# An expert kernel whose gate and up weights lie side by side in SBUF instead of one after the other

**Profiler page.** One profiled execution on the slowest core, in us unless ns is written; L12 is line 12 of the kernel. 1 busy time (PEld: TensorE's weight loads), 2 busy tenths in 40 slices (PEclk: granted clock), 3 DMA queues, 4 the chain that ended last, 5 costly groups with the idle time before them and its releaser, 6 DMA issues. The chain is left out here.

```text
span 626.5 us, 6560 instructions
## 1 busy us (share of the span) xinstructions
PE 510.4 (81%) x2320; PEld 297.6 (48%) x2320; DVE 230.2 (37%) x519; ACT 142.8 (23%) x267; POOL 79.2 (13%) x129
## 2 busy tenths in 40 slices
PE   2899999999999996999944995969695959699700
PEld 2788888547888862454543332323232323233200
DVE  1373112295778756523372111111111102011158
ACT  6301025731343644221110010100000000001223
POOL 4100000010022102000002011111111020301114
PEclk9999999999999998999965997979798988979955
DMA  8503030313055152900085899999999999969373
GB/s 280 192 1 135 0 135 0 135 37 136 0 159 187 38 196 60 404 21 33 33 343 199 337 423 420 419 420 420 421 418 421 404 419 400 422 255 361 120 293 136
DMA packets 33150, 144.62 MB, mean 231 GB/s; under 512 B 6489, under 2 KB 6661, under 8 KB 20320
## 3 DMA queue, kind: packets, MB, share of 16 engines
q1 hardware_dynamic: 22264, 100.57, 40.7%
q10 hardware_dynamic: 3888, 28.31, 11.0%
q0 software_dynamic: 6976, 15.44, 7.4%
HBM read 137.49 MB, written 15.10 MB: 244 GB/s over the span
## 5 line engine op out<-in xcount | busy, mean ns | idle before, releaser
L1389 PE MATMUL ps<-XNT,WC 128*128 128x260 f32 x640 | 143.3, 383 | 1.2 <-PE ps L1389 0.6
L1389 PEld LDWEIGHTS ps<-XNT,WC 128*128 128x128 f32 x640 | 120.7, 190 | 22.9 <-issue 4.0
L1628 PE MATMUL ps<-WC,XRC 128*64 128x512 f32 x128 | 65.3, 669 | 3.8 <-DMA GY<-in_exp_w 3.8
L1628 PE MATMUL ps<-GY,XRC 128*64 128x512 f32 x128 | 65.3, 669 | 0.0
L1550 PE MATMUL ps<-WC,GY 128*128 128x512 f32 x128 | 58.8, 612 | 2.6 <-DVE GY L1183 2.1
L1628 PE MATMUL ps<-SLOT,XRC 128*64 128x512 f32 x240 | 58.6, 612 | 2.7 <-DMA SLOT<-in_exp_w 2.6
L1616 PE MATMUL ps<-IDENT,T 128*128 128x128 f32 x128 | 24.0, 348 | 42.5 <-DMA T<-xn_rows,GIDX 41.1
L1293 DVE TENSOR_TENSOR XRC<-ps,XRC 128x256 f32<-128x256 f32 x16 | 6.8, 424 | 117.5 <-ACT XRC L809 117.5
L809 ACT ACTIVATE XRC<-ps 128x256 f32<-128x256 f32 x16 | 6.1, 383 | 176.0 <-PE ps L1628 176.0
L1288 DVE TENSOR_TENSOR XRC<-ps,G 128x512 f32<-128x512 f32 x32 | 20.6, 685 | 59.0 <-PE ps L1616 59.0
L608 POOL DMA_INDIRECT expert_rows<-T,SIDX x16 | 16.1, 1008 | 204.2 <-ACT T L823 191.3
(11 more groups left out here) (273 smaller groups left out, 594.6 us busy)
## 6 DMA issues: line engine op xcount, KB each, us to landing
SLOT<-in_exp_w SPq DMA_DIRECT2D x32, 1024.0 KB, 18.6
WC<-in_exp_w SPq DMA_DIRECT2D x18, 1024.0 KB, 8.7
GY<-in_exp_w SPq DMA_DIRECT2D x16, 1024.0 KB, 16.9
WC<-in_exp_w ACTq DMA_DIRECT2D x14, 1024.0 KB, 10.1
SLOT<-in_exp_w ACTq DMA_DIRECT2D x13, 1024.0 KB, 10.1
WC<-in_w_in SPq DMA_DIRECT2D x6, 2048.0 KB, 8.8
WC<-in_w_out SPq DMA_DIRECT2D x2, 2048.0 KB, 8.1
X<-in_x_prompt SPq DMA_DIRECT2D x4, 512.0 KB, 5.6
```

The costliest lines, as they stand in the source:

```text
L1389: ins = pe.matmul(ps[:, 0:HALF], WC[:, j % 2, k, m * P:(m + 1) * P], XNT[:, k, hf * HALF:(hf + 1) * HALF], start=(k == 0), stop=(k == KD - 1))
L1628: ins = pe.matmul(PS[2 + p][at:at + CAP, :].rearrange("t (h f) -> t h f", h=2), XGT[p][:, k, at:at + CAP], weights[two][0][:, :, k, :], st ...
```

**Starting point.**

| | before |
|---|---|
| time, median of 3 | 627.13 us (626.24 to 628.34) |
| the profiled execution: its time, its span | 628.34 us, 626.5 us |
| TensorE matmul busy | 510.4 us (81%) |
| VectorE, ScalarE, GpSimd busy | 37%, 23%, 13% |
| mean granted clock of TensorE | 0.908 |
| DMA packets, bytes | 33150, 144.62 MB |
| SP queue (q1): packets, MB, share of 16 engines | 22264, 100.57, 40.7% |
| ACT queue (q10): the same | 3888, 28.31, 11.0% |

**Computes.**

```python
D_MODEL, D_EXPERT, N_EXPERTS = 1024, 256, 32        # each token goes to 2 experts

def _hier_moe(xn, wg, bg, we, be, w1, w3, w2):
    ...                                              # gates: the weights of 2 of 32 experts per token
    h = jax.nn.silu(jnp.einsum('td,edf->tef', xt, w1)) * jnp.einsum('td,edf->tef', xt, w3)
    h = h * gates[:, :, None].astype(h.dtype)
    y = jnp.einsum('tef,efd->td', h, w2)
```

**Change tried.** w1 and w3 of an expert no longer lie one behind the other in a partition (`h k f`). For each `k` the 256 columns of w1 are followed by the 256 of w3, so that the matmul reads one stretch of 512. Each of the two DMAs writes eight pieces of 256 elements per partition, 512 elements apart. Bytes, number of DMAs, waits and matmuls stay as they are.

```diff
-        W13 = [s[:, 0:4096].rearrange("p (h k f) -> p h k f", h=2, k=KD) for s in (SLOT0, SLOT1, WCF, GYF)]
+        W13 = [s[:, 0:4096].rearrange("p (k f) -> p k f", k=KD) for s in (SLOT0, SLOT1, WCF, GYF)]
...
-        W13_KEPT = XNF[:, 0:4096].rearrange("p (h k f) -> p h k f", h=2, k=KD)
+        W13_KEPT = XNF[:, 0:4096].rearrange("p (k f) -> p k f", k=KD)
...
             def load_w13(e, slot, w13=None):
                 w13 = W13[slot] if w13 is None else w13
                 for half, w in enumerate((exp_w1, exp_w3)):
-                    sp.dma_start(w13[:, half], w[0, e].rearrange("(p k) f -> p k f", k=KD)).then_inc(s_w13[slot], 16)
+                    sp.dma_start(w13[:, :, half * FE:(half + 1) * FE],
+                                 w[0, e].rearrange("(p k) f -> p k f", k=KD)).then_inc(s_w13[slot], 16)
...
-                        ins = pe.matmul(PS[2 + p][at:at + CAP, :].rearrange("t (h f) -> t h f", h=2), XGT[p][:, k, at:at + CAP],
-                                        weights[two][0][:, :, k, :],
+                        ins = pe.matmul(PS[2 + p][at:at + CAP, :], XGT[p][:, k, at:at + CAP], weights[two][0][:, k, :],
                                         start=(k == 0), stop=(k == KD - 1), tile_position=(0, at), skip_group_check=True)
```

**Effect.** The kernel now needs 5.4% more time.

The changed kernel takes 660.35 us (659.24 to 661.88), the kernel before 627.64 us on the same chip: ratio 1.0542, interval 1.0519 to 1.0566, so 33 us slower.

The account below looks back on a forecast made before the run. It took weight transfers to bound the experts stage. Smaller packets cost at most 69 us; a third, 23 us, less about 2 us for four loads ahead of the stage, gave 21 us more: 648 us, range 634 to 678 us.

Parts of the forecast that it names:

- The bound: Experts, about 330 to 580 us: weight transfers bound it, queues adding up to about 98% of the 16 engines.
- No gain from the contiguous read: Up projection matmul: one stretch of 512 instead of two of 256, 592 against 595 ns, no gain expected.
- Eight packets for one: w1 and w3 loads: each 8 KB run per partition becomes eight of 1 KB, so eight packets for one.
- the third of the bound: Weight loads in a packed stream: a third of the 69 us upper bound was taken, 23 us.
- only four loads as ahead of the stage: Weight loads before the experts stage: four of 64, taking about 2 us off the 23 us.
- the bound's line: Packet cost through the 2 KB w_in load and 8 KB weight packets: 19 ns fixed and 37 ns per KB.
- The rival half: Experts stage: engines hide packet costs, 404 GB/s stays, gathers land sooner, about 626 us; no own chance, within 0.3%: 0.08.

**Why the prediction was right, and where its size was off.**

It forecast 648 us (634 to 678), slower, and the measured 660.35 us is inside, with the loss larger than the central value: 33 us instead of 21.

Main cause: the new layout turns each 8 KB packet of w1 and w3 into eight of 1 KB, in a stage that the DMA engines bind, and they move 348 GB/s in 1 KB packets where they moved 418 to 424 in 8 KB ones. Of the 64 loads of 1.049 MB, 56 run while TensorE works through the experts: 58.7 MB take 168.7 us at 348 GB/s and 140.5 to 138.5 us at 418 to 424, so 28 to 30 us more. The stage grew by 32.6 us from its first `up` matmul to its last, and its last scatter started 30.1 us later (623.86 against 593.79 us). The 2 to 4 us beyond the rates were not taken apart. TensorE's waits for transfers rose by 33.4 us, its busy time stayed (510.4 and 510.5 us). With loads split so that 1 KB packets fill the old layout without gaps, and the old matmul, the kernel still took 665.73 us; with two `k` of a matrix side by side, so 2 KB packets, 644.83 us.

**The bound was read rightly.** The prediction took the stage to be bound by the weight transfers. The queues added up to 98% of the engines' time from 350 to 560 us, and TensorE's waits there ended with transfers. After the change 360 GB/s came through instead of 404, with engines as busy as before.

**No gain from the contiguous read: right.** The forecast rested on 592 and 595 ns for the two forms. With the new matmul alone and the old transfers, so that it read the wrong weights, the kernel took 627.51 us (ratio 1.0016, interval 0.9993 to 1.0040), its median still 592 ns.

**Eight packets for one: right.** The SP queue went from 22264 to 79608 packets for the same 100.57 MB.

**The step that was mis-sized: the third of the bound.** From the 2 KB load of w_in (93 ns a packet) the prediction worked out at most 134 ns more for eight packets of 1 KB than for one of 8 KB, and then took a third of it, 45 ns, for a packed stream, without a row that gave the third. By the rates of the streams, shared by 16 engines, a 1 KB packet takes 47.1 ns (348 GB/s) and an 8 KB one 313.6 (418 GB/s), so it is 8 x 47.1 - 313.6 = 63 ns (68 with 424 GB/s for 8 KB), about half of the 134. That the range held, with the centre 12 us too low, rests on the choice of a third and not on a row. The prediction also left out only four loads as ahead of the stage; eight had landed before it, and 56 loads x 128 x 63 to 68 ns over 16 engines are 28 to 30 us. The fixed cost is 9 to 10 ns a packet and not the 19 of the bound's line. That line rested on 93 ns for a 2 KB packet of a lone transfer, by the time in the records; a steady 2 KB stream has 89 ns by the same count (105.1% of 16 x 8 us over 1,510 packets), in records that overlap, and 84.7 by its rate. The Trainium skill, page DMA: Bandwidth & Descriptors, section Why small descriptors are slow (HBM only), puts a fixed overhead of about 3 cycles on each packet on trn2. At the 850 MHz that the Trainium skill gives for the fabric on that page, section Where 436 GB/s comes from, this is an estimated 3.5 ns. That three packet sizes lie on one line here agrees with a fixed overhead for each; its size does not agree, and the measured 9 to 10 ns decide.

**The rival half happened.** The other way that the prediction named was that the stage keeps its 404 GB/s and small packets only let the gathers in sooner, for about 626 us. The rate was not kept, but the gathers did land sooner (12.9 to 8.2 us from issue), and TensorE's wait for them fell from 35.8 to 6.5 us. The kernel gained nothing by it, because the wait for weights rose from 6.4 to 69.1 us: in a stage bound by transfers a shorter wait for one is paid back at the next. The Trainium skill, page DMA: Bandwidth & Descriptors, section Queues, rings and completion order, says that an engine takes turns between its queues packet by packet, where a packet is typically a group of 9 to 17 descriptors. That the gathers gained when their neighbours' pieces shrank agrees with such turns; how many pieces an engine took in a turn here no run shows.

Not settled: where in the path of a packet the 9 to 10 ns are spent (making the packets, reading DRAM, the engine, or writing SBUF), and why the kernel with 2 KB packets lost 18 us where its rate of 387 GB/s accounts for some 11 to 13. One limit on packets per microsecond doesn't explain the lower rates, since the 2 KB stream, with about half as many packets per microsecond, ran at 387 GB/s and not at 418 or more; nor does one queue, since two of them with 1 KB packets together moved the same 348.

**What to carry to other kernels.**

Where transfers bind a stage, the layout in SBUF is chosen by the DMA: keep the stretch that is contiguous on both sides long (8 KB here), and let the matmul read in pieces, which cost nothing at two pieces of 256. Take the price of a packet size from the GB/s of a stretch in which a queue has work waiting and only that size runs, since the records of overlapping packets overstate it. Such a price is not yet the time: the transfers can pause for a slot as well, or fill pauses that were there. A wait that disappears in a transfer-bound stage is no gain until the bytes per microsecond rise.

**What the runs showed of the hardware that wasn't expected.**

- The cost of packet size does not stop at 1 KB: steady streams from DRAM ran at 348, 387 and 418 to 424 GB/s in packets of 1, 2 and 8 KB, which is about 38 ns per KB and 9 to 10 ns a packet on one engine.
- The queue that issues a load of many packets is held up in doing so. The SP queue's instructions for the slot tiles, in ns, min/median/max, before and then after:

```profile
L439 SPq DMA_DIRECT2D SLOT<-in_exp_w x30: 332/364/729, 248.3 to 539.1; - x30
```

```profile
L439 SPq DMA_DIRECT2D SLOT<-in_exp_w x30: 546/3272/9558, 246.6 to 565.7; - x30
```

  The SP queue does nothing else, and no cost of this shows in the trace; what it costs on the queue of an engine that also computes was not measured. With w2 in 1 KB packets too, single issues on ScalarE's queue took up to 2.8 us, where the changed kernel had at most 0.56 us.
- Slowing one stream can be about half free: w2 in 1 KB packets cost 6 us of an expected 13, and the holes in which the engines had had less to move were gone.
